# A hybrid decoder step on eight cores: one exponential for both attention maps, a ring of two bank pairs, and more buffers for late pages

## What was changed

- Both maps of a step share one pair of neighbouring banks and one exponential; the ring has two pairs instead of four banks, and `eE` two double buffers. Each value product of a step waits for the whole exponential; ACT waits for all value products of step m - 2.
- The ends of groups move: combination from last + 1 to last + 2, squares from + 4 to + 5, mean and root from + 5 to + 6, scaling from + 7 to + 9, turn from + 8 to + 10, copy to `mixT` from + 9 to + 11. The root waits for the scaling of the group before.
- The lambda vectors, the norm's gains, the mask and the broadcast query of sample 1 are loaded by SP near the end of the state-space stage, ahead of L834, to places that are free then. The second half of the lambda work on DVE moves behind the key of step 4, and the self products ahead of it.
- The late keys have four buffers and the late values four, the values where attention's key buffers were. Tiles T + 4 are gathered where T + 3 and T + 2 were, and eight gathers stand at the start instead of five.

The diff, cut to its core:

```
@@ ssm_stage @@
+        g.late.vL = [at("l_vb%d" % j, [128, 4, 512], BF16, g.buf_at + 16384 + 4096 * j) for j in range(4)]
...
             sp.wait_ge(s_hf, 1)
+            sp.dma_start(out=g.qbc1[:], in_=AP(g.qscr.tensor, 512, [[0, 128], [1, 512]])).then_inc(g.s_qb1, 16)
+            sp.dma_start(out=g.lv[:].rearrange("p a b -> p (a b)"), in_=AP(g.lamv.tensor, 0, [[0, 128], [1, 256]])).then_inc(g.s_apar, 16)
+            sp.dma_start(out=g.late.gs[:], in_=AP(g.gsub.tensor, 0, [[0, 128], [1, 128]])).then_inc(g.s_apar, 16)
+            sp.dma_start(out=g.late.m8[:], in_=g.mask8).then_inc(g.s_apar, 16)
             sp.dma_start(out=g.o_h, in_=gl[:, 2]).then_inc(s_out, 16)
@@ class Late @@
-        self.kL = [at("l_kt%d" % j, [128, 4, 512], F32, g.low_at + 8192 * j) for j in range(3)]
-        self.vL = [at("l_vb%d" % j, [128, 4, 512], BF16, g.low_at + 24576 + 4096 * j) for j in range(2)]
+        self.kL = [at("l_kt%d" % j, [128, 4, 512], F32, g.low_at + 8192 * j) for j in range(4)]
...
-        g.pool.wait_ge(g.k_red, T - 3 if T < 53 else T - 2)
+        g.pool.wait_ge(g.k_red, T - 3)
...
-        g.pool.wait_ge(g.v_done, T - 1)
+        g.pool.wait_ge(g.v_done, T - 3)
@@ attn_stage @@
-        psS = [g.ps("psS%d" % j, [128, 512], F32, st_) for j in range(4)]
+        psS = [g.ps("psS%d" % j, [128, 2, 512], F32, st_) for j in range(2)]
-        eE = [F("eE%d" % j, [128, 512], BF16) for j in range(4)]
+        eE = [F("eE%d" % j, [128, 2, 512], BF16) for j in range(2)]
...
-            if k >= 4:
-                kind, a, c = USES[k - 4]
+            if k >= 2:
+                kind, a, c = USES[k - 2]
                 pe.wait_ge(*read_by[kind](a, c))
...
+            b_ = pe_bank("qk", m, 0)
             for c in range(2):
-                a = pe.matmul(pe_bank("qk", m, c)[:, qlo:512], ...
+                a = pe.matmul(b_[:, c, qlo:512], ...
...
+            pe.wait_ge(s_ex, m + 1)
             for c in range(2):
-                pe.wait_ge(s_ex, 2 * m + c + 1)
...
-                for c in range(2):
-                    i = 2 * m + c
-                    if i >= 4:
-                        act.wait_ge(s_av, i - 3)
-                    act.activation(out=eE[i % 4][:, qlo:512], in_=bank["qk", m, c][:, qlo:512], func=AF.Exp, scale=0.125)._wait_ge(s_qk, i + 1).then_inc(s_ex, 1)
+                if m >= 2:
+                    act.wait_ge(s_av, 2 * m - 2)
+                act.activation(out=eE[m % 2][:, :, qlo:512], in_=bank["qk", m, 0][:, :, qlo:512], func=AF.Exp, scale=0.125)._wait_ge(s_qk, 2 * m + 2).then_inc(s_ex, 1)
...
-                if m - 4 in last_m:
+                if m - 5 in last_m:
                     act_squares(...)
-                if m - 9 in last_m:
+                if m - 11 in last_m:
                     act_store(...)
...
         def pool_root(x, n):
+            if x:
+                pool.wait_ge(s_ob, x)
...
         def dve_prompt():
             for m in range(len(STEPS)):
                 dve_samples(m)
-                if m - 1 in last_m:
+                if m == 4:
+                    dve_lambda()
+                if m - 2 in last_m:
                     dve_combine(...)
-                if m - 5 in last_m:
+                if m - 6 in last_m:
                     dve_mean(...)
-                if m - 7 in last_m:
+                if m - 9 in last_m:
                     dve_scale(...)
@@ out_stage @@
-            for T in (50, 51, 52):
+            for T in (50, 51, 52, 53):
                 late.gather_k(T)
-            for T in (48, 49):
+            for T in (48, 49, 50, 51):
                 late.gather_v(T)
...
-                    if x == x_ + 1 and T + 3 < 64:
-                        late.gather_k(T + 3)
+                    if x == x_ + 1 and T + 4 < 64:
+                        late.gather_k(T + 4)
                 for T, x_ in late.V_UP.items():
-                    if x == x_ + 1 and T + 2 < 64:
-                        late.gather_v(T + 2)
+                    if x == x_ + 1 and T + 4 < 64:
+                        late.gather_v(T + 4)
```

More of the change, by code:

```diff
@@ L1088, in attn_stage @@
         kt_, vb_, pE = g.kt, g.vb, g.pE
-        qbc = [F("s_qbc%d" % j, [128, 512]) for j in range(2)]
+        qbc = [F("s_qbc0", [128, 512]), g.qbc1]
         prs = F("s_prs", [NSC, 512])
         vall = F("s_vall", [128, 512])
-        late = g.late = Late(g)
+        late = g.late
         gs, ss, half, m8, pick, zz, sself, coef, osm = late.gs, late.ss, late.half, late.m8, late.pick, late.zz, late.sself, late.coef, late.osm
@@ L1097, in attn_stage @@
         osb = [F("osb%d" % j, [128, 8, 129]) for j in range(2)]
[L1099 removed]
+        s_par, s_lam, s_lex = g.s_apar, g.sem("a_lam"), g.sem("a_lex")
         s_qk, s_ex, s_av, s_osb = (g.sem("a_" + k) for k in ("qk", "ex", "av", "osb"))
@@ L1103, in attn_stage @@
         s_sx, s_v = g.s_sx, g.v_done
-        s_qb = [g.sem("a_qb%d" % j) for j in range(2)]
+        s_qb = [g.sem("a_qb0"), g.s_qb1]
         s_pp = g.sem("a_pp")
@@ L1118, in attn_stage @@
         exps_by = lambda T: 1 if T < 16 else 2 + (T - 16) // 2
-        USES = [("qk", 0, 0), ("qk", 0, 1)]
+        USES = [("qk", 0, 0)]
         for m in range(len(STEPS)):
             if m + 1 < len(STEPS):
-                USES += [("qk", m + 1, 0), ("qk", m + 1, 1)]
+                USES += [("qk", m + 1, 0)]
             USES += [("sum", s_, 0) for s_ in ends(m, 1)] + [("pick", s_, 0) for s_ in ends(m, 3)]
[L1125 to L1128, removed]
+            if m - 10 in last_m:
+                USES.append(("turn", last_m.index(m - 10), 0))
+        psT = [t_.bitcast(BF16)[:, 0, 0:512] for t_ in psS]
+        bank = {u: psT[k % 2] if u[0] == "turn" else psS[k % 2] if u[0] == "qk" else psS[k % 2][:, 0, :] for k, u in enumerate(USES)}
+        read_by = {"qk": lambda m, c: (s_ex, m + 1), "turn": lambda x, _: (s_mx, x + 1), "sum": lambda s_, _: (s_rz, s_ + 1), "pick": lambda s_, _: (s_acc, s_ + 1)}
         def pe_bank(*use):
             k = USES.index(use)
-            if k >= 4:
-                kind, a, c = USES[k - 4]
+            if k >= 2:
+                kind, a, c = USES[k - 2]
                 pe.wait_ge(*read_by[kind](a, c))
@@ L1157, in dve_params, with dve_lambda @@
             dve.reduce_sum(out=lam[:, 2:3], in_=lv[:, 2, :], axis=AX.X).then_inc(s_lam, 1)
+            od.up(dve.memset(coef[:], 0.0))
+            dve_own(dve.tensor_tensor(out=prs[:, :], in0=g.qsf[:, :], in1=g.ksf[:, :], op=ALU.mult))
+            dve.reduce_sum(out=sself[:, 0, :], in_=prs[:, :].rearrange("p (a d) -> p a d", d=64), axis=AX.X)._wait_ge(od.h, od.n).then_inc(s_slf, 1)
+            dve.wait_ge(s_slf, 1)
+        def dve_lambda():
             dve.wait_ge(s_lex, 1)
@@ L1185, in sp_samples @@
         def sp_samples():
-            for s_ in (1, 2):
-                sp.dma_start(out=qbc[s_ % 2][:], in_=AP(g.qscr.tensor, s_ * 512, [[0, 128], [1, 512]])).then_inc(s_qb[s_ % 2], 16)
+            sp.dma_start(out=qbc[0][:], in_=AP(g.qscr.tensor, 2 * 512, [[0, 128], [1, 512]])).then_inc(s_qb[0], 16)
             sp.wait_ge(s_slf, 1)
@@ L1263, in pe_qk @@
                 for c in range(2):
-                    pe.matmul(bank["qk", m, c][:, qlo:qlo + 128], lhsT=idb[:, :], rhs=negm[:, :], start=False, stop=True).then_inc(s_qk, 1)
+                    pe.matmul(b_[:, c, qlo:qlo + 128], lhsT=idb[:, :], rhs=negm[:, :], start=False, stop=True).then_inc(s_qk, 1)
         def pe_av(m):
@@ L1300, in pe_turn @@
             else:
-                b_ = pe_bank("turn", x, 0).bitcast(BF16)[:, 0:512]
+                b_ = pe_bank("turn", x, 0)
             for qt in range(4):
@@ L1352, in act_store @@
             h, QB = x // 4, x % 4
-            act.activation(out=mixT[:, h, QB * 512:QB * 512 + 512], in_=psO.bitcast(BF16)[:, 2, 0:512] if x == 15 else bank["turn", x, 0].bitcast(BF16)[:, 0:512], func=AF.Copy)._wait_ge(s_tp, x + 1).then_inc(s_mx, 1)
+            act.activation(out=mixT[:, h, QB * 512:QB * 512 + 512], in_=psO.bitcast(BF16)[:, 2, 0:512] if x == 15 else bank["turn", x, 0][:, :], func=AF.Copy)._wait_ge(s_tp, x + 1).then_inc(s_mx, 1)
         def pool_root(x, n):
+            if x:
+                pool.wait_ge(s_ob, x)
             pool.tensor_tensor(out=ss[:n, 2, :], in0=ss[:n, 1, :], in1=half[:n, :], op=ALU.pow)._wait_ge(s_ms, x + 1).then_inc(s_rt, 1)
@@ L2001, in build_program @@
             g.pso = g.ps("s_pso", [128, 512], F32)
+            g.s_qb1, g.s_apar = g.sem("a_qb1"), g.sem("a_par")
+            g.late = Late(g)
+            g.lv = g.nc.alloc_sbuf_tensor_at("lv", [128, 4, 64], F32, offset=g.low_at)
+            g.qbc1 = g.nc.alloc_sbuf_tensor_at("s_qbc1", [128, 512], F32, offset=g.low_at + 12320)
             ssm_stage(g)
```

39 lines of the change are left out of this document (16 added, 23 removed).

## The program it belongs to

```
def diff_attend(q, k, v, q_pos, k_pos, lam):
    s = jnp.einsum('bqhcd,bkhcd->bchqk', q, k) * (ATT_HEAD_DIM ** -0.5)   # c: two maps
    s = jnp.where(k_pos[None, :] <= q_pos[:, None], s, NEG_INF)
    p = jax.nn.softmax(s, axis=-1)
    pd = p[:, 0] - lam * p[:, 1]
    return jnp.einsum('bhqk,bkhe->bqhe', pd, v)

o = rmsnorm(diff_attend(...), lw['subln_g'], SUBLN_EPS) * (1.0 - lambda_init)
```

## Baseline

| what | value |
|---|---|
| median of 3 runs | 1282.7 us |
| lowest and highest | 1276.87 and 1295.03 us |
| the profiled execution | 1281.9 us |
| span of its slowest core (core 3) | 1280.3 us |
| PE, DVE, ACT, POOL busy | 1002.0, 823.7, 575.9, 378.0 us |

### Its profile

The page is one execution under the profiler, slowest core; times in us unless marked ns, Lnnn a source line. Parts: engine busy times, 40 slices in busy tenths (PEclk is TensorE's granted clock), DMA queues, the critical chain, the costliest instruction groups (busy, mean ns, idle before and its releaser), DMA issues.

```text
span 1280.3 us, 19001 instructions; the slowest of 8 cores (1257.2 to 1280.3 us)
## 1 busy us (share of the span) xinstructions
PE 1002.0 (78%) x6248; PEld 516.0 (40%) x6248; DVE 823.7 (64%) x1226; ACT 575.9 (45%) x1196; POOL 378.0 (30%) x343
## 2 busy tenths in 40 slices
PE   2568879264744677776779879788999999999998
PEld 0233434132422344443435445344555555444443
DVE  2796778855744868777875868676676666522222
ACT  1345556743433577676775225233445443311111
POOL 4122333536551343343410026875111210000000
PEclk9678899568877686788799889898999999999999
DMA  8744674559359798787946795989533996322331
GB/s 160 195 150 147 196 242 166 150 89 157 104 116 207 192 221 192 169 198 188 214 122 206 199 253 141 212 189 189 93 60 70 160 169 105 85 99 101 117 111 51
DMA packets 63694, 197.99 MB, mean 155 GB/s; under 512 B 10816, under 2 KB 21696, under 8 KB 54896
## 3 DMA queue, kind: packets, MB, share of 16 engines
q0 software_dynamic: 29520, 133.22, 49.1%
q1 hardware_dynamic: 34080, 63.56, 15.9%
HBM read 233.27 MB, written 29.62 MB: 205 GB/s over the span
## 4 chain that ended last, share of the span: by engine, by line
PE 42%; DVE 20%; issue 14%; DMA 12%; POOL 5%; ACT 3%; SPq 3%; another core or an unknown queue 0%; DVEq 0%; ACTq 0%; POOLq 0%
PE opx L1878 13%; PE opx L1785 6%; PE optr L1790 5%; PE opx L1790 4%; PE fpa L1785 3%; DVE s_kt L141 3%; PE opx L1643 3%; DMA l_vb<-cache_v,s_idx 3%; DVE l_sc L142 2%; DMA kt_early<-cache_k,s_idx 2%; PE psO L1276 2%; DMA raw_cs<-c_re 2%; DMA z_v<-cache_v,s_idx 2%; DMA wup<-w_up 2%; DMA s_qbc<-qscr 1%
## 5 line engine op out<-in xcount | busy, mean ns | idle before, releaser
L1878 PE MATMUL opx<-wdb,mT 128*128 128x512 bf16 (+1 forms) x748 | 161.7, 379 | 1.7 <-DVE cbuf L1834 1.7
L1326 ACT ACTIVATE eE<-psS 128x512 bf16<-128x512 f32 (+3 forms) x320 | 149.8, 538 | 26.9 <-PE psS L1264 18.4
L1276 PE MATMUL psO<-vA,eE 128*128 128x129 bf16 x1088 | 117.9, 251 | 43.3 <-ACT eE L1326 37.2
L1785 PE MATMUL opx<-hn2T,wup 128*128 128x412 bf16 (+1 forms) x584 | 117.9, 345 | 1.3 <-DMA wup<-w_up 1.1
L1276 PEld LDWEIGHTS psO<-vA,eE 128*128 128x128 bf16 x1088 | 81.2, 112 | 85.8 <-issue 82.7
L1804 ACT ACTIVATE cbuf<-opx,f_cvb,f_cvw 128x410 f32<-128x410 f32 (+1 forms) x73 | 50.6, 693 | 140.4 <-PE opx L1785 135.0
L1878 PEld LDWEIGHTS opx<-wdb,mT 128*128 128x128 bf16 (+1 forms) x748 | 72.5, 97 | 90.8 <-issue 2.5
L1790 PE MATMUL opx<-hn2T,wup 128*128 128x410 bf16 (+1 forms) x448 | 87.3, 337 | 0.0
L1790 PE MATMUL optr<-hn2T,wup 128*128 128x410 bf16 (+1 forms) x432 | 85.0, 339 | 0.0
L116 POOL DMA_INDIRECT s_kt<-cache_k,s_idx x34 | 44.8, 1318 | 124.1 <-DVE l_sc L142 120.3
L1830 DVE SCALAR_TENSOR_TENSOR cbuf<-opx,f_cvw,cbuf 128x410 f32<-128x410 f32 (+1 forms) x73 | 46.8, 641 | 52.6 <-ACT cbuf L1804 52.3
(11 more groups left out here) (327 smaller groups left out, 1890.0 us busy)
## 6 DMA issues: line engine op xcount, KB each, us to landing
wup<-w_up POOLq DMA_DIRECT2D x38, 512.0 KB, 9.2
xt<-xp SPq DMA_DIRECT2D x16, 512.0 KB, 7.6
oxt<-xp SPq DMA_DIRECT2D x16, 512.0 KB, 7.2
xscr<-oxt SPq DMA_DIRECT2D x16, 512.0 KB, 4.3
dxt<-xscr SPq DMA_DIRECT2D x16, 512.0 KB, 3.7
o_yp<-dxt SPq DMA_DIRECT2D x16, 512.0 KB, 2.6
wdb<-w_down POOLq DMA_DIRECT2D x22, 256.0 KB, 11.8
winb<-w_in POOLq DMA_DIRECT2D x4, 1024.0 KB, 15.1
```

The costliest lines, as they stand in the source:

```text
L1276: a = pe.matmul(accO(i), lhsT=eE[(2 * m + c) % 4][:, qt * 128:(qt + 1) * 128], rhs=vA[:, kb, h, :], start=first, stop=(kb == 4 * QB + qt), ...
L1326: act.activation(out=eE[i % 4][:, qlo:512], in_=bank["qk", m, c][:, qlo:512], func=AF.Exp, scale=0.125)._wait_ge(s_qk, i + 1).then_inc(s_e ...
L1785: m = pe.matmul(pa[x % 3][:, :nb + 2], lhsT=wup[0][WBUF[sn]][:, kc, k * 128:(k + 1) * 128], rhs=hn2T[:, kc, c0:c0 + nb + 2], start=(kc == ...
L1878: m = pe.matmul(px[i % 2][:n, hf, :], lhsT=mT[:, fc, c0:c0 + n], rhs=wdb[:, fc, hf * 512:(hf + 1) * 512], start=(fc == 0), stop=(fc == NFC ...
```

## Measured

New time over old: 0.961, so faster.

The changed kernel takes **1236.9 us** (median of 4 runs, 1231.1 to 1284.6) against 1283.4 us for the kernel before on the same chip (4 runs). The ratio is 0.961, with a 95% interval of 0.952 to 0.971. Medians are over all runs; ratios leave disturbed executions out, and none is given where too few others were left. The forecast was 1241 us. The profiled execution took 1231.1 us.

A forecast was written before the change was run, and what follows sets the result against it. Attention was taken as bound by waits between engines, the up projection by PE with waits for value pages. 1281.9 - 15.1 (start) - 6 (attention behind it) - 20 (late buffers) = 1240.8, so 1241 us; range 1217 to 1267.

The forecast's parts named there:

- Start: Start of attention: early small loads end DVE's wait, score exponentials go on at 407.9 instead of 422.99; gain 15.1 us.
- Rival 5: Start of attention stays as it was because the first key pages, not the parameters, end last; 1256 us, chance 0.04.
- Ends of groups: Attention: later steps remove 18 of PE's 24.3 us of waits for `aob`; bounds 8 and 24.3.
- the delayed combination: Attention, DVE: a combination one step later pushes the key behind it; cost 2 us, at most 9.
- The pair: Attention: one exponential for a step lengthens the cycle to 1.12 to 1.20 us; cost 10 us, bounds -5 and +18.
- Attention behind the start: Sum for attention after its start: -18 + 2 + 10 = -6 us, from -24 to +20.
- Late buffers: First part of the up projection: earlier gathers remove PE's waits for value pages; -20 us, bounds -5 and -27.
- rival 1: Up projection: pages come in time but weight slabs don't, so DMA takes back the late gain; 1261 us, chance 0.11.
- Its signs: Profile marks: `aob` wait below 7 us, DMA above 0.8 from 770 to 800 us, `wup` under 5, attention about 275.

The follow-up runs named there:

- e_scale: Changed kernel with four single banks and narrow exponentials, and combination, squares, mean and root at their old places; scaling, transposes and store stay two steps later; 1247.9 us.
- e_comb: `e_scale` with the combination moved from last + 1 to last + 2; 1234.3 us, ratio 0.964.
- u_ring: Changed kernel with only the ring undone: four single banks and two narrow exponentials a step; 1241.6 us.
- u_ring_ends: Changed kernel with the ring and the ends of groups both undone; early parameters and late buffers stay; 1253.8 us, ratio 0.981.
- e_wait: `u_ring`, but PE waits for both exponentials of a step before its value products and a bank's next use; 1239.6 us, ratio 0.966.

## Afterwards

### Why the prediction was right, and where it was not

- **Start: right in time and mechanism.** 15.1 us predicted; 15.0 on the slowest cores (31.3 to 16.3), 14.1 on the mean. The chain worked out was 16.2 us from the stage's start to the score exponential (391.7 to 407.9); it is 16.3. SP's four issues cost nothing that could be seen. Rival 5 fell.
- **Ends of groups: right size, wrong reason.** -18 predicted, -20.2 and -19.6 measured. But I priced PE's wait for `aob` and gave it to the slack between root and turn. That slack alone gave 3.9 us, the scaling behind DVE's wait for the root 6.0 more, and the combination one step later another 10.5. The step that failed is the one that counted the delayed combination as a cost ("I put 2 us for it, at most 9"): it is the largest rung of the ladder. DVE had reached the combination before ACT had copied the accumulator and stood there, 26.6 us in all in `e_scale` and 10.9 in `e_comb`. How this reached PE is only in part known: ACT's wait for key scores fell by just 2.0 us there (7.7 to 5.7), PE's for `aob` by 6.8, and most of the time came back as clock, as said below. ACT's wait for key scores did not double in the changed kernel: 10.3 us before, 7.2 after, means of the cores.
- **The pair: mechanism right, term too large.** +10 predicted, +4.3 and +4.9 measured, inside the bounds. A full step at full clock takes 1.11 us, just under my 1.12 to 1.20; the two steps that I followed, 2.21 to 2.47 us, would by halving have given 1.11 to 1.24. And I gave no credit for the wide instruction, which comes out 3 us ahead of narrow ones with the same hand-over.
- **Attention behind the start** was thus forecast at -6 and came at -15.9: 2 us from the size of the ends, 2 from the combination's sign, 5 from the pair make 9 of the 10 missing. (The range of -24 to +20 was also too narrow at its lower end: the lower bounds of the parts, -24.3 and -5, add up to -29.)
- **Late buffers: mechanism right, term too large.** -20 predicted, -15.0 measured, -14.3 by undoing it. The 18.2 us of waits in the earlier trace rows are those of the slowest core, which waits most; the eight cores waited 14.1 us on the mean (11.2 to 18.2). On the slowest cores the stretch did shrink by 19.4 (157.8 to 138.4), but that compares the core that waited longest with another one. What the queue took back is small: all cores together show 22.3 us of waits for `wup`, 2.8 a core, and the kernel with the slab issued earlier is 3.1 us below `u_ring` and 3.9 below the changed kernel in this stretch. The Trainium skill (DMA: Bandwidth & Descriptors, SWDGE vs HWDGE vs iDMA) says that GpSimd's DMAs have one queue; by that rule rival 1 had the whole gain lost. The new wait does appear, and it goes when the slab is issued first, but it is a seventh of the term.
- So the stretch of late pages loses 15 us, not the 20 by which 143 were to become "some 123 us".
- **Its signs.** PE's wait for `aob` is 6.9 us (below 7), the DMA engines are busy 1.00 of 770 to 800 us (above 0.8), and attention takes 262 us against some 275. For `wup` the prediction gave two signs that clash, a wait under 5 us if it was right and any wait if it was wrong; the wait is 2.8 us a core.

The total came within 5 us because attention gave 10 us more and the late pages 5 less than forecast: part of the closeness is luck, errors of opposite sign.

### What to carry to other kernels

Where engines work through fixed lists, don't add up the wait of the bounding engine alone: look at every engine for an instruction that stands at a semaphore with work for others queued behind it, since an instruction placed later can pay where it was counted as a cost. A wait that leaves PE when one piece is moved may come back through two other engines, so test the pieces in a ladder. And take the waits of a term from all cores: the slowest core's are the largest, not the typical ones.

### What the runs showed of the hardware

- From `e_scale` to `e_comb` the time fell by 10.5 us, and 7.1 of that is PE's busy time (194.0 to 186.9), for the same products, with the mean granted clock up from 0.80 to 0.85. A change of order on DVE was thus mostly paid out as TensorE clock. The two rungs before it, 9.9 us together, took idle time away and left the clock at 0.80 to 0.81. From `u_ring_ends` to `u_ring` 9.6 of the 20.2 us are PE's busy time, about half. What in PE's pattern decides this isn't settled.
- Waiting for both exponentials of a step, ahead of its value products and of a bank's next use, costs 7.9 us over 160 steps (`e_wait` against `u_ring`), 0.05 a step. With one exponential of 1024 columns (1024 ns) in place of two the net cost is 4.9.
- With the DMA engines full, the second half of a slab, 512 KB, was issued at 791.66 us, behind a page gather, and released PE 15 us later, at 806.64 (the changed kernel's chain of work that ended last, 780 to 812 us):

```profile
791.66 14.98 DMA wup<-w_up
```
